# A Hyena, mLSTM and mixture-of-experts block: quartered first gather, filter network on both partition halves, joined mLSTM directions

### Which function is being tuned?

```python
# D=1024, L=512 latent and 256 context tokens, 16 experts of width 2048, 64 tokens each
def hyena_filter(L, w1, b1, w2, b2, w3, b3, w4, freq):
    ...                                    # z: L x 33
    h = jnp.sin(freq * (z @ w1 + b1))      # width 64
    h = jnp.sin(freq * (h @ w2 + b2))
    h = jnp.sin(freq * (h @ w3 + b3))
    h = (h @ w4).astype(f32)               # 2 x 512 taps
    ...
# mLSTM, per chunk of 128, forward and backward direction
num = jnp.einsum('bhts,bhsv->bhtv', s, vt) + w_inter[..., None] * jnp.einsum('bhtk,bhkv->bhtv', qt, C)
den = jnp.sum(s, axis=-1) + w_inter * jnp.einsum('bhtk,bhk->bht', qt, n)
h = num / jnp.maximum(jnp.abs(den), jnp.exp(-m_t))[..., None]
...
def ec_moe(h, w_router, w_gate, w_up, w_down):
    aff = jax.nn.softmax((h @ w_router).astype(jnp.float32), axis=-1)
    g, idx = lax.top_k(jnp.swapaxes(aff, 1, 2), cap)
    xs = jax.vmap(lambda hb, ib: hb[ib])(h, idx)
    a = jnp.einsum('becd,edf->becf', xs, w_gate)
    u = jnp.einsum('becd,edf->becf', xs, w_up)
    ye = jnp.einsum('becf,efd->becd', jax.nn.silu(a) * u, w_down) * g[..., None].astype(h.dtype)
    ...
```

### What was edited?

The filter network's 512 positions, held on 64 partitions before, lie as two halves of 256 on partitions 0 to 63 and 64 to 127, with its weights loaded twice; tap products alternate between the halves, and two vector pieces move (the sums of the tap weights between the layers, the conditioning vector among the taps). The gate product is cut in three groups of 256 tokens. A step of the numerators is one chunk with both directions, in place of two chunks of one direction; one product covers the carried part of both. Row broadcasts of the two directions alternate and use 32 rows each. The first gather is cut in quarters, each one ahead of the products that use it, in four accumulators instead of two.

```diff
-            for n, w in enumerate((fw1[0:FEMB, :], fw2[0:FH, :], fw3[0:FH, :])):
+            for n in range(3):
...
                 for half in range(2):
...
+                    r = slice(FH * half, FH * (half + 1))
+                    if n == 0:
+                        w, src = fw1[0:FEMB, :], zft[0:FEMB, half * LC:(half + 1) * LC]
+                    else:
+                        w, src = (fw2, fw3)[n - 1][r, :], fh[r, :]
+                    x = mm(B[2][r, (n % 2) * LC:(n % 2 + 1) * LC], w, src, start=True, stop=True)
+                x.then_inc(S["p_fil"], 1)
...
-        TAPS = [(1, 0), (0, 0), (0, 1), (0, 2), (0, 3), (1, 1), (1, 2), (1, 3)]
+        TAPS = [(1, 0), (1, 2), (0, 0), (0, 2), (0, 1), (0, 3), (1, 1), (1, 3)]
...
+                r = slice(FH * (c // 2), FH * (c // 2 + 1))
...
-                mm(B[b][:, :], fh[0:FH, c * P:(c + 1) * P], fws[0:FH, w, :], start=True, stop=True)\
+                mm(B[b][:, :], fh[r, (c % 2) * P:(c % 2 + 1) * P], fws[r, w, :], start=True, stop=True)\
...
-                mm(B[0][0:16, :], wgate_sb[:, k, :], ht[:, k, LC:], start=(k == 0), stop=(k == KD - 1))
-                x = mm(B[0][32:48, 0:LC], wgate_sb[:, k, :], ht[:, k, 0:LC], start=(k == 0), stop=(k == KD - 1))
+                for n in range(3):
+                    x = mm(B[0][32 * n:32 * n + 16, 0:LC], wgate_sb[:, k, :], ht[:, k, n * LC:(n + 1) * LC],
+                           start=(k == 0), stop=(k == KD - 1))
...
+                for c in range(NLT):
+                    for d in range(2):
+                        r, rows = 32 * d + 4 * step_of(d, NCT + c) + h, slice(32 * d, 32 * d + 32)
+                        x = mm(B[mb_bank(h, d)][:, c * P:(c + 1) * P], ident[rows, r:r + 1].to_broadcast([32, P]),
+                               mrow_t[rows, :], start=True, stop=True)
...
+                carried = cstate[po:po + DK, :, :, :].rearrange("p d s n -> p (d s) n")
+                for c in range(NLT):
...
+                    mm(B[bb][:, 0:2 * (DV + 1)].rearrange("p (d n) -> p d n", d=2), qt[po:po + DK, h // 2, c * P:(c + 1) * P],
+                       carried[:, c:8 - c:7 - 2 * c, own], start=True, stop=True)
+                    if c == 0:
+                        pe.wait_ge(S["v_sw"], 2 * h + 2)
+                    for d in range(2):
+                        o = d * (DV + 1)
+                        x = mm(B[ba][:, o:o + DV + 1], ebufs[h % 2][:, d, c * P:(c + 1) * P], v1[:, NCT + c, h, :],
                                start=True, stop=True)
...
+            def gather_quarter(q):
+
+                for k in range(2):
+                    for c in range(NLT):
+                        x = mm(B[FIRST_BANK[q]][:, k * P:(k + 1) * P], x3[:, c, pair_rows(2 * q + k)], psel[:, c, :],
+                               start=(c == 0), stop=(c == NLT - 1))
+                x.then_inc(S["p_xs"], 1)
...
+                        if e2 == 0 and first:
+                            if q == 0:
+                                gather_quarter(0)
+                            if q < 3:
+                                gather_quarter(q + 1)
+                            pe.wait_ge(S["a_xs" if q % 2 else "v_xs"], 2 * (q // 2) + 2)
...
-            gather_half(-1, 1)
-            gather_half(-1, 0)
             expert_pair(-1, True, False)
```

More of the change, by code:

```diff
@@ L148, in block_kernel @@
         epsc = col[:, 202:203]
-        fqt = col[0:FH, 203:204]
+        fqt = col[:, 203:204]
         slotm = col[:, 204:268].rearrange("p (e c) -> p e c", e=E)
@@ L189, in block_kernel @@
         fw4 = slot(3, 704, 1728)
-        fh = slot(3, 1728, 2240)
-        fa = slot(3, 2240, 2752)
-        ft = slot(3, 2752, 3264)
+        fh = slot(3, 1728, 1984)
+        fa = slot(3, 2240, 2496)
+        ft = slot(3, 2752, 3008)
         dlb = slot(3, 3264, 3776)
@@ L264, in block_kernel @@
         d_vec1, d_vec2, d_cst, d_filt = map(sem, ["d_vec1", "d_vec2", "d_cst", "d_filt"])
-        d_taps, d_dft, d_inv = map(sem, ["d_taps", "d_dft", "d_inv"])
+        d_taps, d_dft, d_inv, d_fw = map(sem, ["d_taps", "d_dft", "d_inv", "d_fw"])
         d_x, d_pos, d_ctx, d_row, d_gate, d_wr = map(sem, ["d_x", "d_pos", "d_ctx", "d_row", "d_gate", "d_wr"])
@@ L293, in block_kernel @@
         NTI = len(TILES)
+        FIRST_BANK = [6, 7, 4, 5]
         LOADS = [("m", 0, 0), ("m", 1, 1), ("m", 2, 0), ("m", 3, 1), ("i", 0, 0), ("m", 4, 1), ("i", 1, 1),
@@ L338, in _ @@
             rows(vr2, R_MLN, A["ml_norm"][0], 4)
-            sp.dma_start(fw3[0:FH, :], A["filt_w3"][0]).then_inc(d_taps, 16)
-            sp.dma_start(fw4[0:FH, :], A["filt_w4"][0]).then_inc(d_taps, 16)
+            for half in range(2):
+                sp.dma_start(fw3[FH * half:FH * (half + 1), :], A["filt_w3"][0]).then_inc(d_fw, 16)
+            for half in range(2):
+                sp.dma_start(fw4[FH * half:FH * (half + 1), :], A["filt_w4"][0]).then_inc(d_taps, 16)
             sp.dma_start(hyb[0:1, :], A["hyena_bias"]).then_inc(d_taps, 16)
@@ L512, in _ @@
             tr(B[1][:, 0:R2_ROWS], vr2[0:R2_ROWS, :], upper(R2_ROWS)).then_inc(S["p_vt"], 1)
-            for n, w in enumerate((fw1[0:FEMB, :], fw2[0:FH, :], fw3[0:FH, :])):
[L515 to L518, removed]
-                for half in range(2):
[L520 to L523, removed]
+            for n in range(3):
+                if n < 2:
+                    pe.wait_ge(*((d_filt, 32), (d_fw, 64))[n])
+                if n:
+                    pe.wait_ge(S["a_fil"], n)
+                for half in range(2):
+                    r = slice(FH * half, FH * (half + 1))
[5 more added lines that the diff above has]
+                x.then_inc(S["p_fil"], 1)
                 if n == 0:
@@ L530, in _ @@
             pe.wait_ge(S["v_fws"], 2)
-            pe.wait_ge(S["a_fil"], 6)
+            pe.wait_ge(S["a_fil"], 3)
             for n, (w, c) in enumerate(TAPS):
                 b = 4 + n % 4
+                r = slice(FH * (c // 2), FH * (c // 2 + 1))
                 if n >= 4:
                     pe.wait_ge(S["v_kf"], n - 3)
-                mm(B[b][:, :], fh[0:FH, c * P:(c + 1) * P], fws[0:FH, w, :], start=True, stop=True)\
+                mm(B[b][:, :], fh[r, (c % 2) * P:(c % 2 + 1) * P], fws[r, w, :], start=True, stop=True)\
                     .then_inc(S["p_kf"], 1)
                 users[b] = (S["v_kf"], n + 1)
-            users[2] = users[3] = (S["a_fil"], 6)
+            users[2] = users[3] = (S["a_fil"], 3)
             def weights(kind, i):
@@ L633, in _ @@
             for k in range(KD):
-                mm(B[0][0:16, :], wgate_sb[:, k, :], ht[:, k, LC:], start=(k == 0), stop=(k == KD - 1))
-                x = mm(B[0][32:48, 0:LC], wgate_sb[:, k, :], ht[:, k, 0:LC], start=(k == 0), stop=(k == KD - 1))
+                for n in range(3):
+                    x = mm(B[0][32 * n:32 * n + 16, 0:LC], wgate_sb[:, k, :], ht[:, k, n * LC:(n + 1) * LC],
+                           start=(k == 0), stop=(k == KD - 1))
             x.then_inc(S["p_gt"], 1)
-            users[0] = (S["a_gt"], 2)
+            users[0] = (S["a_gt"], 3)
             def hyena_tile(i):
@@ L652, in _ @@
             hyena_tile(0)
-            pe.wait_ge(S["a_gt"], 2)
+            pe.wait_ge(S["a_gt"], 3)
             take(1)
@@ L765, in prepare @@
                 for d in range(2):
[L766 to L773, removed]
+                    take(mb_bank(h, d))
+                for c in range(NLT):
[3 more added lines that the diff above has]
+                               mrow_t[rows, :], start=True, stop=True)
+                        if c == NLT - 1:
+                            x.then_inc(S["p_mb"], 1)
+                for d in range(2):
+                    users[mb_bank(h, d)] = (S["v_d"], 2 * h + d + 1)
             def product_spectrum(n):
@@ L809, in numerators @@
                 po = DK * (h % 2)
[L810 to L821, removed]
+                own = slice((h // 2) * (DV + 1), (h // 2 + 1) * (DV + 1))
+                carried = cstate[po:po + DK, :, :, :].rearrange("p d s n -> p (d s) n")
+                for c in range(NLT):
+                    n = 4 * h + c
+                    ba, bb = 4 + 2 * (n % 2), 5 + 2 * (n % 2)
+                    take(ba)
+                    take(bb)
+                    mm(B[bb][:, 0:2 * (DV + 1)].rearrange("p (d n) -> p d n", d=2), qt[po:po + DK, h // 2, c * P:(c + 1) * P],
+                       carried[:, c:8 - c:7 - 2 * c, own], start=True, stop=True)
+                    if c == 0:
+                        pe.wait_ge(S["v_sw"], 2 * h + 2)
+                    for d in range(2):
+                        o = d * (DV + 1)
+                        x = mm(B[ba][:, o:o + DV + 1], ebufs[h % 2][:, d, c * P:(c + 1) * P], v1[:, NCT + c, h, :],
                                start=True, stop=True)
[L823 to L826, removed]
+                    x.then_inc(S["p_num"], 1)
+                    users[ba] = users[bb] = (S["v_tot"], n + 1)
             def inverse(i):
@@ L978, in gate_up @@
```

(90 more changed lines are left out.)

### What does the profiler show before the change?

How to read it: one execution, slowest core, us unless ns; L and a number is a source line. 1 busy time by engine, 2 the same in 40 slices (tenths; PEclk the granted TensorE clock), 3 DMA queues, 4 the chain that set the end, 5 groups by cost and what they waited for, 6 DMA issues and landing times.

```text
span 1420.9 us, 13086 instructions
## 1 busy us (share of the span) xinstructions
PE 1265.4 (89%) x5388; PEld 558.8 (39%) x5388; DVE 320.4 (23%) x650; ACT 187.9 (13%) x379; POOL 35.2 (2%) x58
## 2 busy tenths in 40 slices
PE   5999999999996899898988988989898898998875
PEld 2444454447554534234332433423433243342321
DVE  4522500557443111020020110102102012010214
ACT  2400010013241011011010100101101010010102
POOL 2000001000000010000000000000000000000001
PEclk9999999998996899999999999999999999999998
DMA  8724331332406499999999999999999999999991
GB/s 328 269 68 169 119 116 62 119 132 105 178 2 251 167 429 427 427 428 428 427 430 428 428 428 428 428 429 429 428 428 428 428 428 428 428 429 429 428 409 60
DMA packets 44258, 455.81 MB, mean 321 GB/s; under 512 B 5864, under 2 KB 5976, under 8 KB 16322
## 3 DMA queue, kind: packets, MB, share of 16 engines
q1 hardware_dynamic: 43666, 455.18, 76.8%
q0 software_dynamic: 384, 0.07, 0.0%
q10 hardware_dynamic: 176, 0.09, 0.0%
HBM read 453.24 MB, written 2.10 MB: 320 GB/s over the span
## 4 chain that ended last, share of the span: by engine, by line
PE 63%; DMA 28%; DVE 5%; ACT 2%; issue 2%; POOL 0%; DVEq 0%; ACTq 0%; POOLq 0%
DMA ring<-in_w_exp_up 27%; PE B L1013 16%; PE B L644 6%; PE B L989 6%; PE B L990 6%; PE B L956 4%; PE B L863 4%; PE B L730 3%; PE B L1055 2%; PE B L795 2%; PE B L688 2%; PE B L555 1%; PE B L594 1%; PE B L836 1%; PE B L998 1%
## 5 line engine op out<-in xcount | busy, mean ns | idle before, releaser
L989 PE MATMUL B<-ring,moe 128*64 128x512 f32 x1024 | 470.3, 614 | 86.1 <-DMA ring<-in_w_exp_up 71.0
L990 PE MATMUL B<-ring,moe 128*64 128x512 f32 x1024 | 468.7, 615 | 0.0
L989 PEld LDWEIGHTS B<-ring,moe 128*64 128x64 f32 x1024 | 141.3, 141 | 243.6 <-issue 222.7
L1013 PE MATMUL B<-ring,moe 128*64 128x512 f32 x1008 | 221.4, 597 | 0.3 <-DVE moe L1763 0.3
L1759 DVE TENSOR_TENSOR moe<-moe,B 64x512 f32<-64x512 f32 x64 | 43.8, 684 | 747.5 <-ACT moe L1270 746.2
L990 PEld LDWEIGHTS B<-ring,moe 128*64 128x64 f32 x1024 | 141.2, 141 | 145.5 <-issue 145.5
L1013 PEld LDWEIGHTS B<-ring,moe 128*64 128x64 f32 x1008 | 71.3, 138 | 138.9 <-issue 136.8
L1270 ACT ACTIVATE moe<-B 64x512 f32<-64x512 f32 x64 | 37.8, 591 | 530.2 <-PE B L990 529.1
L644 PE MATMUL B<-ring 128*128 128x512 f32 x192 | 85.4, 604 | 0.0
L1055 PE MATMUL B<-moe 128*128 128x512 f32 x128 | 64.4, 618 | 9.7 <-DVE yacc L1752 7.9
L956 PE MATMUL B<-moe,xl 128*128 128x128 f32 x512 | 64.3, 286 | 2.6 <-DVE moe L1737 2.6
(11 more groups left out here) (301 smaller groups left out, 841.3 us busy)
## 6 DMA issues: line engine op xcount, KB each, us to landing
ring<-in_w_exp_gate SPq DMA_DIRECT2D x64, 2048.0 KB, 25.4
ring<-in_w_exp_up SPq DMA_DIRECT2D x64, 2048.0 KB, 28.5
ring<-in_w_exp_down SPq DMA_DIRECT2D x63, 2048.0 KB, 27.0
ring<-in_w_mod SPq DMA_DIRECT2D x12, 2048.0 KB, 7.6
ring<-in_w_in SPq DMA_DIRECT2D x6, 2048.0 KB, 8.1
ring<-in_w_out SPq DMA_DIRECT2D x2, 2048.0 KB, 7.7
xl<-in_x SPq DMA_DIRECT2D x1, 2048.0 KB, 21.4
ring<-in_pos SPq DMA_DIRECT2D x1, 2048.0 KB, 25.6
```

The costliest lines, as they stand in the source:

```text
L989: mm(gate, lhs, wg[:, k, cols], **flags)
L990: x = mm(up, lhs, wu[:, k, cols], **flags)
L1013: x = mm(B[5][CAP * half:CAP * (half + 1), :], hdt[:, q // 2, k * P + at:k * P + at + CAP], wd[:, k, half * CH:(half + 1) * CH], start=(q ...
```

### What were the times without the change?

| what | value |
|---|---|
| median of three runs | 1422.8 us |
| the profiled execution: time, span | 1423.07 us, 1420.9 us |
| TensorE, VectorE, ScalarE busy | 1265.4, 320.4, 187.9 us |
| chain that ended last | PE 63%, DMA 28%, DVE 5%, ACT 2% |
| read from HBM | 453.24 MB |
| rate once the experts stream | 427 to 430 GB/s |
| position rows, issued at 8.15 us, to landing | 25.6 us |

### Faster or slower?

Change in run time: -1.5%.

The changed kernel takes 1401.32 us (median of four runs, 1399.97 to 1402.57) against 1422.13 us before: a ratio of 0.9853, 95% interval 0.9835 to 0.9871. The profiled execution after took 1401.15 us. Each ratio in this document is to runs of the kernel before that were taken beside the runs it belongs to.

What follows compares the result with a forecast made beforehand. The prediction took one chain, mostly on TensorE, up to 476 us, then the expert weight stream at 428 GB/s, as the bound. Savings of 7 + 3.4 + 4 + 3.6 = 18 us ahead of the stream gave 1405 us, range 1397 to 1414.

Steps and rivals of the forecast that it cites:

- four gains in the stages ahead of the expert stream: Before the expert weights stream: prologue 7 us, gate product 3.4, numerators with row products 4, first gather 3.6; 18 us in all.
- The way: Expert weights stream almost without a gap after 476 us, so the end moves with the start of that stream.
- Taps, "about 7 us": Filter network: eight taps take 14.00 us; alternating row halves saves about 7 us if neighbours overlap.
- Filter steps, "perhaps 1 us more", 7 taken in all: Prologue: half as many filter steps save perhaps 1 us beyond the taps; 7 us counted because most can pass.
- The position rows as the limit: Prologue: position rows land only near 34 us, but the squares needing them run near 47 us, so most can pass.
- Gate product, 3.4 us: Gate product: 16 wide instructions of 0.43 us each; three column groups of 256 need half the columns, saving 3.4 us.
- Numerators and row products, "so I count 4": Joined carried part frees 6.7 us, paired row products another 2 or so; 4 us counted because of VectorE.
- VectorE's 1.6 us per step with two accumulators: Numerators: VectorE needs about 1.6 us per step with two buffers, the reason for counting only 4 us.
- Gather, 3.6 us on the stream: First gather: later ring slots also wait for the third quarter, where the stream closes its gap; 3.6 us saved.
- "5 to 6": First gather: with two quarters ahead of the products, the first ring slot comes free 5 to 6 us earlier.

### Why was the prediction right, and where its terms were off?

The forecast was 1405 us, between 1397 and 1414, by four gains in the stages ahead of the expert stream; measured were 1401.32 us against 1422.13. The way held: what is saved before the stream comes out at the end. The main cause of the gain is the filter network on two halves of the partitions. With it alone put back and the rest of the change kept, the kernel took 1413.19 us, 11.9 us more, and the modulation transposes, the mark behind the prologue, moved from 50.69 back to 59.77 us. The closeness of the sum is in part luck: the four terms gave 18.3 us against 18, but the prologue gave 2.3 us more than its term, the numerators 1.15 and the gather 0.9 less.

- **Taps, "about 7 us", with the row halves overlapping: right.** They went from 13.99 to 7.68 us. On one row half an instruction started every 0.85 us, on both halves two did. The Trainium skill, "TensorE: Matmul & The Clock Gate", Part 3 (Packing small matmuls), says that products on distinct row groups run side by side; the trace agrees. It also has matmuls start strictly in program order; with the first half's four taps placed ahead of the second's, the second half's began at 20.96 us, before the fourth tap of the first half (22.66 us), while the first half went on at 1.7 us per tap; so the measurement decides.
- **Filter steps, "perhaps 1 us more", 7 taken in all: too small.** The prologue gave 9.34 us. The taps start 3.2 us earlier (17.41 against 20.59 us): three steps stand in place of six, and VectorE, which no longer begins with the tap weights, starts on the first at 8.91 in place of 9.78 us. The modulation products ran at full rate from their start: 3.64 us, not 5.24. Their start moved by 10.2 us, from 35.66 to 25.46.
- **The position rows as the limit: right in kind.** They land near 36 us, VectorE waits 9.3 us for them, and with the taps in an order that does not alternate, 1.7 us longer, the modulation transposes came only 0.18 us later.
- **Gate product, 3.4 us: right.** 7.0 became 3.64 us; with the gate product alone put back the kernel took 1405.06 us, 3.7 us more.
- **Numerators and row products, "so I count 4": 2.85 us.** Of these, 1.90 us lie in the numerators' stage, where TensorE's work fell by 6.65 us and its idle time rose by 4.75; the other 0.95 us lie in the stage before, with the row products of two of the four heads (1.79 to 1.09 us each in the chain). The step of the prediction that failed is the reason given for the loss, VectorE's 1.6 us per step with two accumulators. The step is indeed 1.7 us, but with its three denominator operations left out, at 1.1 us per step, TensorE's wait for VectorE fell only from 5.3 to 4.1 us. VectorE's order weighed more: with two steps moved ahead of the next head's decay weights both waits of 1.51 us went, one of 1.01 us came, and the sum fell to 3.3 us. Neither the joined numerators nor the row products were put back alone, so their share of the time is read from the chain.
- **Gather, 3.6 us on the stream: 2.7 us.** The first ring slot came free 4.8 us earlier, as "5 to 6" had it nearly, but the stream closes its gap at the second release of slots, which came 2.6 us earlier. Of the 2.7 us, 1.1 come from putting quarters between products; with the whole gather ahead but evicted in quarters, 1.6 us of the gain stayed.
- **Not in the sum.** 1.66 us in the router stage: TensorE ran there at a mean granted clock of 0.84 in place of 0.70. With the denominators left out, this stage was as slow as before the change, 1.98 and 3.44 us, in a kernel that has the same work there. So this is where the clock's changes fell in that execution, not an effect of the change. Another 2.0 us of the profiled spans lie behind the stream's start (4.67 less 2.7). Single executions differ by more than that: from the first gather product to the end, five other traces of kernels with the same code there took 949.1 to 953.2 us, against 950.5 here. So these 2.0 us need no cause in the change, and whether they have one stays open. The medians, 20.8 us apart, have 1.1 us less than the profiled spans.

### What carries over to other kernels?

Where contractions use half the array's rows, place the second half of the work on the other rows: it nearly halved the taps here (13.99 to 7.68 us), and products that did not alternate still met, later (9.39 us). Before making an engine's stage shorter, look at the order of work on the engine that frees its accumulators, and for the transfer that will become the limit: here the decay weights ahead of an addition, and position rows landing at 36 us. In a stream that is bound by DMA, an earlier first load is worth only what is left of it at the release that closes the gap: 2.7 of 4.8 us here.

### What was not expected of the hardware?

- Rows of the prologue show a granted clock of 1.00 while TensorE ran at half its later rate: before the change 512-column instructions of the taps had a mean of 1065 ns and started 0.85 us apart, and those of the first modulation products had a mean of 812 ns, where the input projection's have 604 and start 0.43 us apart. In the changed kernel the modulation products have 595. The durations, not that column, show the rate there. The kernel before by line, 18 to 42 us:

```profile
L536 PE MATMUL B<-ring 64*128 64x512 f32 x16 | 14.0, 1065 | 2.0 <-ACT ring L1093 2.0
L555 PE MATMUL B<-ring,moe 128*32 128x512 f32 x32 | 5.2, 812 | 1.1 <-DVE moe L1358 1.1
```

- With the first row half's taps all placed first, TensorE began products on idle rows ahead of earlier products queued for busy ones: the fifth tap began at 20.96 us, when the third had only just begun and the fourth had yet to (22.66 us), and from then on three and four tap instructions were in flight.
- In the second half of the overlapped taps VectorE is the limit: from 21.20 us on it has no gap, and after two single-row operations three evictions follow each other in 1.87 us. The Trainium skill, "TensorEngine Tiling (Array Packing)", PSUM Bottleneck, says that tiling does not speed up emptying the accumulators; the trace agrees.
- The granted clock's changes fall differently in executions of the same router code: its last transposes and logits took 3.78 us in the changed kernel (1.41 + 2.37) and 5.42 us (1.98 + 3.44) both with the denominators left out and with two steps moved ahead of the decay weights.
